# Expert slots of a PEER layer that begin with one searched round

**Profile.** The page is one execution under the profiler, slowest core; times in us unless marked ns, Lnnn a source line. Parts: engine busy times, 40 slices in busy tenths (PEclk is TensorE's granted clock), DMA queues, the critical chain, the costliest instruction groups (busy, mean ns, idle before and its releaser), DMA issues.

```text
span 2465.8 us, 29330 instructions
## 1 busy us (share of the span) xinstructions
PE 1850.5 (75%) x10168; PEld 1025.2 (42%) x10168; DVE 1511.9 (61%) x3461; ACT 975.4 (40%) x2503; POOL 665.6 (27%) x608
## 2 busy tenths in 40 slices
PE   7996699988959767777777877776666666666665
PEld 6775498756659643444443333332111111111110
DVE  3116534138745466767778776667766676666754
ACT  3223022321124334555445464444534353434343
POOL 0005000000000023444333433434443344444342
PEclk9998798989979879999999988988666776777666
DMA  4212332123165359999999999999999999999996
GB/s 157 77 43 75 102 108 61 44 69 123 53 230 170 96 210 417 416 416 416 414 411 416 417 409 409 417 417 419 417 421 420 418 418 412 421 419 418 415 414 281
DMA packets 163447, 732.56 MB, mean 297 GB/s; under 512 B 15473, under 2 KB 46261, under 8 KB 89448
## 3 DMA queue, kind: packets, MB, share of 16 engines
q0 software_dynamic: 82944, 604.02, 59.3%
q1 hardware_dynamic: 80360, 126.75, 15.5%
HBM read 711.16 MB, written 16.66 MB: 295 GB/s over the span
## 4 chain that ended last, share of the span: by engine, by line
DMA 45%; PE 8%; DVE 6%; ACT 5%; issue 2%; POOL 0%; ACTq 0%; POOLq 0%; DVEq 0%
DMA lower<-in_experts,upper 44%; PE bank L2266 5%; DVE lower L2105 4%; PE bank L1806 2%; ACT upper L2185 1%; ACT upper L2181 1%; ACT upper L2178 1%; ACT L2178 1%; DMA upper<-in_w_pq 1%; PE bank L1803 0%; ACT L2164 0%; POOL lower L2033 0%; DVE upper_w_split L1699 0%; DVE lower L2120 0%; ACT upper_w_split L1629 0%
## 5 line engine op out<-in xcount | busy, mean ns | idle before, releaser
L2266 PE MATMUL bank<-lower,upper 64*64 64x512 f32 x4608 | 796.9, 778 | 458.3 <-ACT upper L2185 455.7
L2033 POOL DMA_INDIRECT lower<-in_experts,upper x576 | 628.7, 1092 | 1565.9 <-PE bank L2266 898.3
L2105 DVE SCALAR_TENSOR_TENSOR lower<-lower 128x1024 f32<-128x1024 f32 x576 | 705.9, 1226 | 451.0 <-DMA lower<-in_experts,upper 449.7
L2266 PEld LDWEIGHTS bank<-lower,upper 64*64 64x64 f32 x4608 | 145.0, 157 | 998.3 <-ACT upper L2185 960.4
L2178 ACT ACTIVATE upper<-upper 128x1 f32<-128x1 f32 x576 | 116.6, 202 | 740.3 <-DVE lower L2105 739.5
L1806 PE MATMUL bank<-upper_x_split,upper_w_split 128*128 128x256 f32 (+1 forms) x2304 | 371.5, 319 | 48.5 <-DVE upper_w_split L1699 42.3
L1806 PEld LDWEIGHTS bank<-upper_x_split,upper_w_split 128*128 128x128 f32 x2304 | 337.9, 205 | 156.8 <-issue 82.3
L266 PE MATMUL bank<-upper_w_split,upper_x_split 128*128 128x512 f32 (+1 forms) x1200 | 277.6, 394 | 6.7 <-DVE upper_w_split L248 6.7
L266 PEld LDWEIGHTS bank<-upper_w_split,upper_x_split 128*128 128x128 f32 (+1 forms) x1200 | 214.8, 179 | 68.3 <-DVE upper_w_split L248 7.3
L2185 ACT ACTIVATE upper<-lower,upper 128x64 f32<-128x64 f32 x576 | 200.4, 348 | 19.2
L2181 ACT ACTIVATE upper<-upper 128x1 f32<-128x1 f32 x576 | 169.7, 295 | 54.4 <-ACT upper L2178 1.5
(11 more groups left out here) (249 smaller groups left out, 1662.6 us busy)
## 6 DMA issues: line engine op xcount, KB each, us to landing
upper<-in_w_in SPq DMA_DIRECT2D x40, 512.0 KB, 3.7
upper<-in_w_pq SPq DMA_DIRECT2D x64, 256.0 KB, 7.3
lower<-in_w_in SPq DMA_DIRECT2D x24, 512.0 KB, 3.6
lower<-in_experts,upper POOLq DMA_INDIRECT x576, 16.2
upper<-in_state_C SPq DMA_DIRECT2D x8, 1024.0 KB, 8.1
out_C_s<-upper SPq DMA_DIRECT2D x16, 512.0 KB, 3.5
upper<-in_w_in SPq DMA_DIRECT2D x32, 256.0 KB, 7.4
lower<-in_x_prompt SPq DMA_DIRECT2D x8, 512.0 KB, 7.4
```

Of the source, the lines that this page charges most:

```text
L2033: pool.indirect_dma_start(ring[place(n)], None, I["experts"], bass.IndirectOffsetOnAxis(numbers[:, g, k:k + 1], 0)).then_inc(arrived[place ...
L2105: dve.scalar_tensor_tensor(out=u, in0=u, scalar=1.0, in1=xn2[:, tile_of(g), :], op0=ALU.mult, op1=ALU.mult, accum_out=dots[:, g % 2, k:k + ...
L2266: ins = pe.matmul(sums_of(c)[i][j * QUAD:(j + 1) * QUAD, :], diag[half, n % NDIAG, :], ring[place(n)][half, D + j * GRP:D + (j + 1) * GRP] ...
```

**Old kernel.**

- time before, median of 3: 2465.57 us (2464.72 to 2465.76)
- profiled execution, its own time: 2467.62 us
- its span: 2465.8 us
- busy, share of the span: PE 75%, DVE 61%, ACT 40%, POOL 27%
- gathers (software queue): 82944 packets, 604.02 MB
- other transfers (hardware queue): 80360 packets, 126.75 MB
- chain that ended last, by engine: DMA 45%, PE 8%, DVE 6%, ACT 5%
- DMA in 40 slices of 61.6 us, tenths: 4212332123165359999999999999999999999996

**Reference program.**

```python
def peer(xn, w_pq, sub_keys1, sub_keys2, expert_u, expert_v):   # 8 heads, 2 x 128 sub-keys, top 16
    q = (xt @ w_pq).reshape(N, P_HEADS, 2, P_HALF)
    s1 = einsum('nhd,kd->nhk', q[:, :, 0], sub_keys1)
    s2 = einsum('nhd,kd->nhk', q[:, :, 1], sub_keys2)
    v1, i1 = top_k(s1, 16)
    v2, i2 = top_k(s2, 16)
    cand = v1[..., :, None] + v2[..., None, :]        # 256 candidates
    top_s, top_p = top_k(cand, 16)                    # idx: the expert of each
    g = softmax(top_s)
    ...
    a = gelu(einsum('pd,phkd->phk', xs, expert_u[idx]))
    out = einsum('phk,phkd->pd', g * a, expert_v[idx])
y = rmsnorm(x + out)
```

**Change tried.** Slots begin after 8 units, with round 0 alone searched. The eight units of the second query group go one to a slot into slots 0 to 7, and then 112 units go into the next 192 slots. Round 1 is searched two parts a slot in slots 0 to 6, round 2 in slots 10 to 15; the scores of rounds 2 and 3 are made at slot 8. The first four 256 KB loads of query weights are issued at the end of the block before, into a place of their own; the ring's buffer 0 moves to where they were loaded till now.

```diff
--- before.py
+++ after.py
@@ -368,15 +368,16 @@
             env["xn2T"] = A.take(KD, FIRST_TOK, at=at_kT)
             env["junk"] = A.take(D, at=at_kT + KD * FIRST_TOK)
             retire()
-            merge_first(env, hmT, x1, xn2, keys, yr_last, hm_last)
+            early = (A.take(Merge.NF, 1, GRP, at=0), [sem(f"p6m_w_arrived{i}") for i in range(Merge.NF)])
+            merge_first(env, hmT, x1, xn2, keys, yr_last, hm_last, early)
             release()
         A.top = LOWER
         with ExitStack() as upper:
             split_part(upper, "upper6", LAST_TOK, 1)
-            homes = [0, at_kT + KD * LAST_TOK, at_qT, at_qT + 2 * D, at_yrT, at_yrT + 2 * D, at_xnT, at_xnT + 2 * D]
+            homes = [None, at_kT + KD * LAST_TOK, at_qT, at_qT + 2 * D, at_yrT, at_yrT + 2 * D, at_xnT, at_xnT + 2 * D]
             env["junk"] = A.take(D, at=2 * D)
             env["kT_low"] = A.take(KD, LAST_TOK, at=at_kT)
-            experts(env, x1, xn2, keys, yr_last, hm_last, homes)
+            experts(env, x1, xn2, keys, yr_last, hm_last, homes, early)
 
 
 
@@ -1544,7 +1545,7 @@
     NB4 = GRP // P
     NF = 4
 
-    def __init__(self, env, name, tiles, uk, sets, turn_banks, xn, yr, hm, branch, x1, xn2, g_row, lead=None, query=None):
+    def __init__(self, env, name, tiles, uk, sets, turn_banks, xn, yr, hm, branch, x1, xn2, g_row, lead=None, query=None, early=None):
         I, A, sem = env["I"], env["A"], env["sem"]
         self.tiles, self.UK, self.U, self.turn_banks = tiles, uk, KD // uk, turn_banks
         self.sets, self.operands, self.branch, self.merged, self.query = sets, (xn, yr, hm), branch, branch[0], query
@@ -1555,7 +1556,8 @@
         self.NG = self.QUERIES + (QG if query else 0)
         self.x1, self.xn2, self.g_row, self.xn2T, self.junk = x1, xn2, g_row, env["xn2T"], env["junk"]
         self.xs, self.ws, self.ident = env["xs"], env["ws"], env["T"]["ident"]
-        self.wf = A.take(self.NF, uk, GRP)
+        self.wf = early[0] if early else A.take(self.NF, uk, GRP)
+        self.early = early
         self.ms = A.take(NT, 1)
         self.m = len(tiles)
         self.n = sum(rows(c) for c in tiles)
@@ -1569,7 +1571,7 @@
         self.weights = queries[0:self.L]
         self.weights += [whole[g // self.XG][:, :, (g % self.XG) * GRP:(g % self.XG + 1) * GRP] for g in range(5 * self.XG)]
         self.weights += queries[0:self.NG - self.QUERIES]
-        self.arrived = [sem(f"{name}_w_arrived{i}") for i in range(self.NF)]
+        self.arrived = early[1] if early else [sem(f"{name}_w_arrived{i}") for i in range(self.NF)]
         (self.hi, self.lo, self.steps, self.xin, self.row, self.sig, self.gated, self.merge, self.own, self.x1_in, self.squares,
          self.roots, self.normed, self.turned, self.xn2T_in, self.kept) = (sem(f"{name}_{n}") for n in (
              "split_hi", "split_lo", "steps", "x", "row", "sigmoids", "gated", "merged", "own", "x1", "squares",
@@ -1608,6 +1610,8 @@
     def load(self, sp, g, u):
 
         i = self.U * g + u
+        if i < self.NF and self.early:
+            return
         if i >= self.NF:
             sp.wait_ge(self.lo, i - self.NF + 1)
         sp.dma_start(self.wf[:, u % self.NF], self.weights[g][:, u * self.UK:(u + 1) * self.UK, :]).then_inc(self.arrived[u % self.NF], 16)
@@ -1840,7 +1844,7 @@
             pass
 
 
-def merge_first(env, hmT, x1, xn2, keys, yr_last, hm_last):
+def merge_first(env, hmT, x1, xn2, keys, yr_last, hm_last, early):
     nc, I, A, bank, sem = (env[k] for k in ("nc", "I", "A", "bank", "sem"))
     xnT, yrT = env["xnT"], env["yrT"]
     branch = [A.take(KD, FIRST_TOK), A.take(KD, FIRST_TOK)]
@@ -1869,6 +1873,9 @@
                     sp.dma_start(hm_last, hmT[:, :, FIRST_TOK:]).then_inc(moved, 16)
                     sp.dma_start(keys[:, 0], I["keys1"]).then_inc(moved, 16)
                     sp.dma_start(keys[:, 1], I["keys2"]).then_inc(moved, 16)
+            w_pq = I["w_pq"].rearrange("(k p) c -> p k c", p=P)
+            for u in range(merge.NF):
+                sp.dma_start(early[0][:, u], w_pq[:, u:u + 1, 0:GRP]).then_inc(early[1][u], 16)
             sp.wait_ge(moved, 64)
 
         @block.scalar
@@ -1885,7 +1892,7 @@
 
 
 
-def experts(env, x1, xn2, keys, yr_last, hm_last, homes):
+def experts(env, x1, xn2, keys, yr_last, hm_last, homes, early):
     nc, I, O, A, T, bank, sem = (env[k] for k in ("nc", "I", "O", "A", "T", "bank", "sem"))
     NDIAG = 4
     AHEAD = 2
@@ -1893,7 +1900,7 @@
     NSLOTS = NGRP * TOPK
     TILE_SLOTS = G_TILE * TOPK
     NROUND = len(FIRST) * G_TILE
-    HEAD, BULK_SLOTS, BULK, REST_SLOTS = 16, 200, 128, 82
+    HEAD, BULK_SLOTS, BULK, REST_SLOTS = 8, 192, 128, 82
 
     table = A.take(NGRP, TOPK)
     gate = A.take(NGRP, TOPK)
@@ -1929,10 +1936,10 @@
             b -= n
     scored = sem("p6_scored")
     merge = Merge(env, "p6m", LAST, 1, [bank[2:6]], [bank[2:4], bank[4:6]], env["xnT"][:, :, FIRST_TOK:], yr_last, hm_last,
-                  branch, x1, xn2, g_row, lead=(lead_x, lead_query, (scored, NROUND // 2)), query=query)
+                  branch, x1, xn2, g_row, lead=(lead_x, lead_query, (scored, NROUND // 2)), query=query, early=early)
     UNITS = merge.NG * merge.U + 1 + merge.norm_steps + 1
 
-    ring = [A.take(2 * D, at=a) for a in homes]
+    ring = [A.take(2 * D, at=a) if a else A.take(2 * D) for a in homes]
     R = len(ring)
     R0, GROW = R - 2, 8 * (R - 2)
 
@@ -1975,16 +1982,31 @@
 
     def due(n):
 
+        if n < HEAD:
+            return HEAD + n + 1
+        n -= HEAD
         if n < BULK_SLOTS:
-            return HEAD + (BULK - HEAD) * n // BULK_SLOTS
+            return 2 * HEAD + (BULK - 2 * HEAD) * n // BULK_SLOTS
         return min(UNITS, BULK + (UNITS - BULK) * (n - BULK_SLOTS) // REST_SLOTS)
+
+    PARTS = 14
+
+    def searches(g, k):
+
+        if g == 0 and k < PARTS // 2:
+            return [(1, 2 * k), (1, 2 * k + 1)]
+        if g == 0 and k >= 10:
+            return [(2, part) for part in range((k - 10) * PARTS // 6, (k - 9) * PARTS // 6)]
+        if g and g + AHEAD < NGRP and k < PARTS:
+            return [(g + AHEAD, k)]
+        return []
 
     def pair_of(g):
 
         i = (g + 3) // 2
         return i if g % 2 and NROUND // 2 <= i < NGRP // 2 else None
 
-    SCORE_AT = {24: 2, 40: 3, 44: 4, 48: 5, 52: 6, 56: 7}
+    SCORE_AT = {8: 1, 24: 2, 40: 3, 44: 4, 48: 5, 52: 6, 56: 7}
 
     def score_bank(i):
 
@@ -2128,13 +2150,10 @@
                                          op0=ALU.mult, op1=ALU.mult).then_inc(y_done, 1)
 
             units = Pace(merge.vector(dve))
-            units.until(HEAD // 2)
+            units.until(HEAD)
             for part in range(LINKS + 1):
                 top16(0, part)
             weights_of(0)
-            units.until(HEAD)
-            for part in range(LINKS + 1):
-                top16(1, part)
             for g in range(NGRP):
                 c = tile_of(g)
                 if g == LAST[0] * G_TILE:
@@ -2144,12 +2163,10 @@
                 for k in range(TOPK):
                     units.until(due(g * TOPK + k))
                     dot(g * TOPK + k)
-                    if g + AHEAD < NGRP and k <= LINKS:
-                        if k == 8:
-                            weights_of(g + 1)
-                        top16(g + AHEAD, k)
-                    elif k == 8 and g + 1 < NGRP:
+                    if k == 8 and g + 1 < NGRP:
                         weights_of(g + 1)
+                    for r, part in searches(g, k):
+                        top16(r, part)
                     if c and g % G_TILE == 0 and k == TOPK - 1:
                         add(c - 1)
                     if g in FINISH and k == TOPK - 1:
@@ -2193,22 +2210,19 @@
                 act.activation(scores[:, r:r + 2, :], score_bank(i)[:, :].rearrange("p (g k) -> p g k", g=2),
                                ACT.Copy).then_inc(kept_scores, 1)
             units = Pace(merge.scalar(act))
-            units.until(HEAD // 2)
+            units.until(HEAD)
             keep_scores(0)
-            units.until(HEAD // 2 + 2)
+            units.until(HEAD + 2)
             exps(0)
-            units.until(HEAD)
-            keep_scores(1)
-            units.until(HEAD + 1)
             for g in range(NGRP):
                 c = tile_of(g)
                 for k in range(TOPK):
-                    units.until(due(g * TOPK + k) + 1)
+                    units.until(due(g * TOPK + k) + (g * TOPK + k >= HEAD))
+                    if g * TOPK + k - 1 in SCORE_AT:
+                        keep_scores(SCORE_AT[g * TOPK + k - 1])
                     weigh(g * TOPK + k)
                     if k == 2 and pair_of(g) is not None:
                         keep_scores(pair_of(g))
-                    if g * TOPK + k - 2 in SCORE_AT:
-                        keep_scores(SCORE_AT[g * TOPK + k - 2])
                     if k == 4 and g + 1 < NGRP:
                         exps(g + 1)
                     if g in FINISH and k == 6:
@@ -2235,10 +2249,9 @@
```

(7 more changed lines are left out.)

**Predicted.** The prediction took the DMA engines to bound the end, so only their idle time could move it: 2465.6 us less 13 us (idle time and early loads) plus 3 us given back, stated as 2455.5 us, range 2450 to 2461.

**Effect.** Change in run time: -0.66%.

The changed kernel took 2450.93 us (median of 4 runs, 2446.47 to 2452.17) against 2465.66 us; the ratio is 0.9934 with a 95% interval of 0.9917 to 0.9952, a gain of 16.3 us (11.8 to 20.5) by the ratio and 14.7 us by the medians. The profiled execution took 2450.71 us, its span is 2448.9 us.

The account below looks back on a forecast made before the run.

Parts of the forecast that it names:

- the early loads: Head of the chain: loads issued in the earlier block remove the 3.2 us wait, of which 3.0 us is counted.
- the hole: From 900 to 915 us, between early gathers: DMA engines idle 10.1 us, and most of this goes.
- what bounds the end: From about 920 us to the end: DMA engines at 414 to 420 GB/s, same bytes, so only idle time counts.
- the 3 us given back: Loss charged against the gain: 2 us in slots 0 to 7, 1 us in slots 10 to 15.
- The hand-over: Slots 0 to 7: ScalarE and VectorE take turns, about 3.6 us a slot against some 3.1 us of DMA.

**Why the prediction had the cause right and the gain too small.**

**The main cause.** The gain is 14.7 us by the medians and 16.3 by the ratio, and 11 to 13 us of it are one hole in the expert gathers (1.05 MB for each slot, six in flight at the start), a stretch in which the DMA engines stood idle and which the change closes. The seventh gather needs the buffer of the first, and so waits for all work that lies ahead of slot 0's sum. Before, the seventh expert gather was issued 32.2 us behind the first, while the DMA engines ran dry 23.6 us behind it (880.03 to about 903.6 us) and stood still from 905 to 910 us. With the change it is issued 11.8 us behind the first and the engines never run dry: from the first gather to the end the profiled span fell from 1585.8 to 1574.8 us, and to 1573.0 and 1573.6 us in two variants with next to no hole (the change without its early loads, and with the search of round 1 put back ahead of slot 0). A kernel with the early loads alone, with the second query group (eight units of weight load, split and matmuls) and round 1's search both ahead of slot 0, kept the hole and the 1585.8 us. The other 3 us or so are the early loads, the first four weight loads issued at the end of the block before: from the end of that block's last copy to the first split it took 3.8 us with the loads in the experts' block and 0.5 us with them ahead of it.

**Right: what bounds the end.** The prediction held that the bytes stay and only the engines' idle time can move the end. From 918 to 2430 us the mean rate was 415 GB/s with the change and 416 before, and both kernels moved 732.56 MB in all. The single slices of the page before lie between 409 and 421 GB/s, a little wider than the 414 to 420 that the prediction gave for nearly all of them.

**Right: the early loads,** put at 3.0 us. The wait shrank by 3.3 us; from the first copy of the turned tiles in the block before to the first gather, the four traces with the early loads took 33.0 to 33.2 us and the two without 36.2 and 37.3. In time the kernel took 2462.88 us with the loads alone against 2464.73, and 2453.50 with all else but the loads against 2450.93 for the whole change, differences that the times alone would leave unclear.

**Too small: the hole.** The other step that failed is the size of the hole. The prediction added up the idle share of the DMA engines from 900 to 915 us, 10.1 us. Worked out from the bytes, 282, 0, 69, 305 and 372 GB/s in five windows of 5 us against 416, it is 5 x (134 + 416 + 347 + 111 + 44) / 416 = 12.6 us. The share misses the slow return, in the windows behind those of the prediction (stretch, busy of five engines, PEclk, DMA share, GB/s):

```profile
915.00:920.00 5.00, 4.92 (x40) 2.41 (x38) 5.00 (x11) 3.98 (x9) 2.85 (x3) 1.00 0.94 305
920.00:925.00 5.00, 3.15 (x28) 1.90 (x28) 2.71 (x9) 2.94 (x9) 2.14 (x2) 1.00 0.97 372
```

The span from the first gather lies nearer the larger number: it falls by 11.0 us with the whole change, and by 12.2 and 12.8 us in those two variants. With the whole change and with the change without its early loads it should be alike, and it differs by 1.8 us, so it is known no better than that.

**Wrong: the 3 us given back.** This is the larger of the two steps of the forecast that failed: it took 2 us off for the slots 0 to 7, in which units, dot, GELU and search hand on to each other, and 1 us for the search of round 2 in slots 10 to 15, and the runs show no loss in either place. The hand-over was as slow as forecast, 3.6 us from buffer to buffer against 3.1 us of DMA, with 4.9 us around the exponentials' table load. The seventh gather even came later than forecast, 11.8 us behind the first instead of 8 to 10. But by the changed kernel's DMA records the packets of the first six gathers last until 894.5 us, 20.4 us behind the first issue. That leaves a lead of 8.6 us, and 7 slots at 0.5 us too much use up only 3.5 us of it. From 880 to 960 us, slots 10 to 15 included, the changed kernel's engines moved 409 to 424 GB/s in every 5 us window, 416 in the mean. Taking the search of round 1 out of these slots again gave 2450.40 us, the same time. The forecast noted that six gathers in flight cover most of this, and still charged a loss without setting the lead against it.

**The sum.** The forecast was a gain of 13 - 3 = 10 us in all; what it missed is the 3 us that were not given back and the 2.5 us by which it sized the hole too small. With the terms as measured it is 12.6 + 3.3 - 0 = 15.9 us, against 14.7 by the medians, 16.3 (11.8 to 20.5) by the ratio, and 14.0 in the profiled executions counted from the first copy of the turned tiles. What lies between these numbers is no more than the 3 us by which the untouched stages ahead scatter between the traces.

**The two moves are not worth their lengths.** All with the early loads: second query group and search of round 1 both ahead of slot 0 make a hole of 12.7 us, the query group alone 7.1, the search alone 0.8. In time: 2462.88, 2455.95 and 2450.40 us, against 2450.93 with neither. So moving the query group alone already gives all that the two moves give (2462.88 - 2450.40 = 12.5 us), and the search would not have needed moving; with the query group still ahead of slot 0, the search in the slots is worth 6.9 us (2462.88 - 2455.95).

**Where the query group's length comes from.** With the query group alone put back ahead of slot 0 the seventh gather came 27.6 - 11.8 = 15.8 us later behind the first, and 9.8 us lie in one stretch of that kernel's chain, a load of query weights begun while the gathers were under way. The stretch in that kernel's chain, then the same in the kernel before (start, us, what):

```profile
881.59 9.77 DMA lower<-in_w_pq
```

```profile
887.91 9.76 DMA upper<-in_w_pq
```

The first of these loads in the kernel before, with no gather yet under way, took 3.22 us. The Trainium skill's page "DMA: Bandwidth & Descriptors" says under "Issuing engines are not separate DMA queues" that transfers interleave on the same 16 DMA engines whichever engine started them. These durations agree, 9.8 us beside six gathers against 3.2; no run here takes the gathers away from beside that load.

**What to carry to other kernels.**

Where the DMA engines bound a stage, as here, work ahead of its first consumer is free as long as the first buffer comes back before the transfers in flight run out. Six gathers of 1.05 MB lasted 20 us with the few weight loads that the changed kernel has beside them, and some 24 us with the loads of the whole query group. A seventh gather 14.2 us behind the first cost no time. Beyond that moment more is lost than the lateness, since the rate comes back slowly: 3.6, 8.4 and 8.6 us too late made holes of 7.1, 12.7 and 12.6 us. So find that moment in the windows, set the first release against it, and move out only what lies beyond it, first of all what itself needs the DMA engines. Size a hole in transfers by the missing bytes and not by the busy share, and charge no loss for slow slots while the lead is not used up.

**What was not expected of the hardware.**

The DMA engines' busy share and their rate part ways when transfers start again: 0.94 of share at 305 GB/s and 0.97 at 372 after the hole of before, 0.91 at 304 and 0.96 at 332 with the early loads alone, against 1.02 at 416 in the steady state. It is so when they start for the first time, too: 0.79 at 236 GB/s from 875 to 880 us with the change. Why, no run here shows.
